# U tiles at other addresses, small loads issued behind the projection weights, keys turned after block 0's output rows

**Trace summary.** The page is one execution under the profiler, slowest core; times in us unless marked ns, Lnnn a source line. Parts: engine busy times, 40 slices in busy tenths (PEclk is TensorE's granted clock), DMA queues, the critical chain, the costliest instruction groups (busy, mean ns, idle before and its releaser), DMA issues.

```text
span 3072.0 us, 28072 instructions
## 1 busy us (share of the span) xinstructions
PE 1804.3 (59%) x9033; PEld 912.8 (30%) x9033; DVE 1960.1 (64%) x5181; ACT 407.8 (13%) x1087; POOL 1977.8 (64%) x2119
## 2 busy tenths in 40 slices
PE   6975766664666767456666654455555555554335
PEld 3743434331333334223333321122222221211001
DVE  1278666666666765566665566677777777777442
ACT  1022010012201001121010111011101111110001
POOL 0146666666666666676666667777777777776775
PEclk9987878876778788777888775667677667666557
DMA  9779999999999999999999999999999999999998
GB/s 335 288 278 384 404 402 392 403 405 409 398 403 397 404 404 397 408 400 403 403 395 402 399 410 402 390 409 410 406 404 395 410 409 401 408 402 392 406 409 328
DMA packets 374319, 1206.15 MB, mean 393 GB/s; under 512 B 38461, under 2 KB 86993, under 8 KB 374174
## 3 DMA queue, kind: packets, MB, share of 16 engines
q0 software_dynamic: 298336, 1083.61, 89.3%
q1 hardware_dynamic: 70798, 117.86, 10.7%
q10 hardware_dynamic: 5040, 2.90, 0.4%
HBM read 1195.46 MB, written 8.76 MB: 392 GB/s over the span
## 4 chain that ended last, share of the span: by engine, by line
DMA 45%; POOL 20%; PE 14%; DVE 10%; issue 9%; ACT 1%; ACTq 1%; POOLq 0%; DVEq 0%
DMA v_all<-in_expert_v_dram,v_idx 21%; DMA wide<-in_expert_u_dram,u_idx 15%; POOL v_all L1335 10%; DMA u_rows<-in_expert_u_dram,u_idx 8%; PE ps_y L2113 7%; POOL wide L1323 6%; POOL u_rows L1323 3%; DVE wide L1810 3%; DVE u_rows L1810 2%; PE ps_a L2055 1%; PE ps_n L582 1%; PE ps_m L582 1%; DVE pick L1767 1%; PE ps_m L654 1%; ACT h2T L1450 1%
## 5 line engine op out<-in xcount | busy, mean ns | idle before, releaser
L2113 PE MATMUL ps_y<-v_all,spread 128*32 128x512 f32 x4032 | 809.3, 944 | 1080.1 <-DMA v_all<-in_expert_v_dram,v_idx 1067.6
L1335 POOL DMA_INDIRECT v_all<-in_expert_v_dram,v_idx x1008 | 954.2, 947 | 546.2 <-PE ps_y L2113 277.9
L1810 DVE CUSTOM_DVE_ANT_0 wide<-wide,ps_x 128x1024 f32<-128x1024 f32 x684 | 826.8, 1219 | 586.2 <-DMA wide<-in_expert_u_dram,u_idx 554.3
L1323 POOL DMA_INDIRECT wide<-in_expert_u_dram,u_idx x684 | 649.8, 950 | 232.9 <-issue 163.2
L2113 PEld LDWEIGHTS ps_y<-v_all,spread 128*32 128x32 f32 x4032 | 159.3, 145 | 1507.1 <-issue 1484.0
L1810 DVE CUSTOM_DVE_ANT_0 u_rows<-u_rows,ps_x 128x1024 f32<-128x1024 f32 x340 | 411.9, 1219 | 292.4 <-DMA u_rows<-in_expert_u_dram,u_idx 277.0
L1323 POOL DMA_INDIRECT u_rows<-in_expert_u_dram,u_idx x340 | 322.8, 949 | 117.7 <-issue 78.4
L2055 PE MATMUL ps_a<-wide,h2T 128*128 128x256 f32 x1024 | 269.3, 421 | 8.2 <-ACT h2T L1450 6.3
L2055 PEld LDWEIGHTS ps_a<-wide,h2T 128*128 128x128 f32 x1024 | 212.3, 214 | 114.1 <-issue 72.2
L1923 PE MATMUL ps_m<-hT,w_ring 128*128 128x256 f32 x768 | 194.2, 409 | 0.0
L1923 PEld LDWEIGHTS ps_m<-hT,w_ring 128*128 128x128 f32 x768 | 156.1, 210 | 48.5 <-issue 27.1
(11 more groups left out here) (326 smaller groups left out, 1841.7 us busy)
## 6 DMA issues: line engine op xcount, KB each, us to landing
w_ring<-in_w_in_dram SPq DMA_DIRECT2D x60, 512.0 KB, 10.6
v_all<-in_w_ada_dram SPq DMA_DIRECT2D x20, 1024.0 KB, 8.4
v_all<-in_expert_v_dram,v_idx POOLq DMA_INDIRECT x1008, 10.0
w_ring<-in_w_out_dram SPq DMA_DIRECT2D x24, 512.0 KB, 10.6
wide<-in_expert_u_dram,u_idx POOLq DMA_INDIRECT x684
wide<-in_w_in_dram SPq DMA_DIRECT2D x5, 2048.0 KB, 21.4
wide<-in_w_q_dram SPq DMA_DIRECT2D x4, 2048.0 KB, 15.7
out_rows<-in_x_prompt_dram SPq DMA_DIRECT2D x13, 512.0 KB, 6.7
```

The costliest lines, as they stand in the source:

```text
L1323: pool.indirect_dma_start(u_rows[g % URING][:, :], None, t["expert_u"][0], bass.IndirectOffsetOnAxis(ap=idx, axis=0)).then_inc(u_landed[g ...
L1335: pool.indirect_dma_start(home[:, :], None, t["expert_v"][0], bass.IndirectOffsetOnAxis(ap=idx, axis=0)).then_inc(landed, 16)
L1810: dve.tensor_tensor_reduce(rows[:, :], rows[:, :], x, 1.0, 0.0, ALU.mult, ALU.add, acc).then_inc(done, 1)
L2113: last = pe.matmul(ps_y[32 * j:32 * j + 32, c * HALF:(c + 1) * HALF], spread[n % 2][:, 32 * m:32 * m + 32], homes[j][0][:, c * HALF:(c + 1 ...
```

**Starting point.**

| | before |
|---|---|
| median of 3 runs (lowest to highest), us | 3072.79 (3072.71 to 3074.43) |
| profiled execution, us | 3074.09 |
| its span, us | 3072.0 |
| granted TensorE clock, mean share of full speed | 0.748 |
| busy: TensorE matmuls / VectorE / GpSimd / ScalarE | 59% / 64% / 64% / 13% |
| moved by DMA | 1206.15 MB, mean 393 GB/s |
| chain that ended last | DMA 45%, GpSimd 20%, TensorE 14%, VectorE 10%, issue 9% |
| indirect gathers into V / wide / u_rows tiles | 1008 / 684 / 340 |

**Reference program.**

```python
sh1, sc1, gt1, sh2, sc2, gt2 = ada_params(c, w_ada, b_ada)      # silu(c) @ w_ada + b_ada, in six parts
h = rms_norm(x, g_pre_mix) * (1 + sc1) + sh1
p = h @ w_in                                                    # columns b, c, h, u, v
yc, conv_state = short_conv_mixer(b_gate, c_gate, hc, conv_prefix, conv_w)
ys, v_rows = chunk_sgu(u, v, sgu_norm_g, w_s, b_s)
x = x + gt1 * rms_norm(concat(yc, ys) @ w_out, g_post_mix)
h2 = rms_norm(x, g_pre_ffn) * (1 + sc2) + sh2
x = x + gt2 * rms_norm(peer_ffn(h2, ...), g_post_ffn)

# peer_block, for each row: 8 heads, 16 experts of each
q = (xb @ w_q).reshape(tb, 8, 2, 128)
s = einsum('thpc,hpkc->thpk', q, sub_keys)
...                                                             # the best 16 of the sums of two top-16 lists
act = gelu(einsum('tkd,td->tk', expert_u[expert], xb))
return einsum('tk,tkd->td', softmax(cv) * act, expert_v[expert])
```

**Modification.** Four things. (1) `u_rows` is allocated right behind `w_ring`, ahead of `dev_z`, so that its tiles start at multiples of 64 bytes; they now cover memory that the opening still uses, and the fifth U gather waits until the last modulation row is stored. (2) Of the small loads that ScalarE's queue issued early, all but the first two modulation biases, the first gain and the sample rows move to SyncE's queue, behind the projection weights and ahead of the keys: 32 issues. VectorE waits for them before the third modulation row. (3) The four groups of key transposes move from between the projections to the place behind block 0's output rows, into `ps_ada`; ScalarE copies two groups and VectorE two. (4) The four matmul groups of the last modulation row, two of which stood ahead of the first head, all come after the first head's scores.

```diff
-    c_rows = scaled = h2_in
+    c_rows = h2_in
+    scaled = hT[:, 0:KD // 2, :].rearrange("p k n -> p (k n)")
...
-        KEYS_AT = {("m", 0): 0, ("c", 1): 1, ("h", 1): 2, ("b", 1): 3}
...
             for kind in "vchbu":
                 load_group(kind)
+            sp.wait_ge(b_landed, 16 * 2 * QUADS)
+            for j in range(QUADS):
+                all_rows, rows, cols = slice(Q * j, Q * j + Q), slice(Q * j, Q * j + NS), slice(j * P, (j + 1) * P)
+                sp.dma_start(ada_b[all_rows, 2 * PER:2 * MODS, :], quad(t["b_ada"][0:1, :], j)[:, 2 * PER:2 * MODS, :]
+                             .to_broadcast([Q, 2 * MODS - 2 * PER, P])).then_inc(b_landed, 16)
+                for n, name in ((1, "g_post_mix"), (2, "g_pre_ffn")):
+                    sp.dma_start(gains[all_rows, n, :, :], quad(t[name][0:1, :], j).to_broadcast([Q, PER, P])
+                                 ).then_inc(b_landed, 16)
+                sp.dma_start(before[rows, :, :], t["state_conv"][0][:, :, cols]).then_inc(b_landed, 16)
...
+                sp.dma_start(w00[all_rows, :], t["w_s"][0:1, j, 0, 0:1].to_broadcast([Q, 1])).then_inc(b_landed, 16)
+                sp.dma_start(b0[all_rows, :], t["b_s"][0:1, j, 0:1].to_broadcast([Q, 1])).then_inc(b_landed, 16)
             sp.wait_ge(cT_done, 1)
...
-            act.wait_ge(loaded, 16 * 6 * QUADS)
+            act.wait_ge(loaded, 16 * QUADS)
             square(s_x[:, :, :], s_x1, 0)
...
+            def turn_keys(r):
+                if r == 0:
+                    pe.wait_ge(keys_landed, 32)
+                    pe.wait_ge(ada_added, GATE2)
+                if r >= 2:
+                    pe.wait_ge(keys_copied, r - 1)
+                for a in range(4):
+                    c = 4 * (r % 2) + a
+                    last = pe.transpose(ps_ada[r % 2][:, a * P:(a + 1) * P], key_rows[r // 2][:, c * P:(c + 1) * P], ident[:, :])
+                last.then_inc(keys_turned, 1)
...
+            dve.wait_ge(b_landed, 16 * 10 * QUADS)
             add_bias(GATE1)
...
     w_ring = [sb(f"w_ring{i}", [P, KD // 2, 2 * P]) for i in range(2)]
+    u_rows = spare + [sb(f"u_rows{s}", [P, D]) for s in range(URING - 1, len(spare) - 1, -1)][::-1]
     dev_z = sb("dev_z", [P, 2 * (2 + PASS)])
...
-    u_rows = spare + [sb(f"u_rows{s}", [P, D]) for s in range(URING - 1, len(spare) - 1, -1)][::-1]
...
         def gather_u(g, idx):
 
+            if g == len(spare):
+                pool.wait_ge(gate2_stored, 16 * 4)
...
         opening["out_std"]()
+        opening["keep_keys"](0)
+        opening["keep_keys"](1)
         opening["sums_squared"]()
         opening["x1_std"]()
...
         opening["block_x1"]()
+        opening["keep_keys"](2)
+        opening["keep_keys"](3)
...
+        opening["turn_keys"](0)
+        opening["turn_keys"](1)
         opening["sample_sums"]()
-        opening["gate2"](0)
-        opening["gate2"](1)
+        opening["turn_keys"](2)
+        opening["turn_keys"](3)
         opening["total"](1)
         turn(0)
         queries(0)
         opening["total"](2)
         turn_queries(0)
+        pe.wait_ge(opening["keys_copied"], 4)
         scores(0)
-        opening["gate2"](2)
-        opening["gate2"](3)
+        for n in range(4):
+            opening["gate2"](n)
         for f, of in head_parts(1):
             f(of)
         rows_back(0)
```

More of the change, by code:

```diff
@@ L321, in sync @@
                 load_group(kind)
+            sp.wait_ge(b_landed, 16 * 2 * QUADS)
[7 more added lines that the diff above has]
+                sp.dma_start(before[rows, :, :], t["state_conv"][0][:, :, cols]).then_inc(b_landed, 16)
+                sp.dma_start(conv_w[all_rows, :, :].rearrange("p c k -> p (c k)"),
+                             t["conv_w"][0:1, cols, :].rearrange("a c k -> a (c k)").to_broadcast([Q, 3 * P])
+                             ).then_inc(b_landed, 16)
+                sp.dma_start(s_gain[all_rows, :], t["sgu_norm_g"][0:1, cols].to_broadcast([Q, P])).then_inc(b_landed, 16)
+                sp.dma_start(w00[all_rows, :], t["w_s"][0:1, j, 0, 0:1].to_broadcast([Q, 1])).then_inc(b_landed, 16)
+                sp.dma_start(b0[all_rows, :], t["b_s"][0:1, j, 0:1].to_broadcast([Q, 1])).then_inc(b_landed, 16)
             sp.wait_ge(cT_done, 1)
@@ L438, in scalar @@
             for j in range(QUADS):
-                act.dma_start(ada_b[Q * j:Q * j + Q, :, :], quad(t["b_ada"][0:1, :], j).to_broadcast([Q, 2 * MODS, P])
-                              ).then_inc(b_landed, 16)
+                act.dma_start(ada_b[Q * j:Q * j + Q, 0:2 * PER, :], quad(t["b_ada"][0:1, :], j)[:, 0:2 * PER, :]
+                              .to_broadcast([Q, 2 * PER, P])).then_inc(b_landed, 16)
             act.wait_ge(c_landed, 32)
@@ L443, in scalar @@
             for j in range(QUADS):
-                for n, name in enumerate(("g_pre_mix", "g_post_mix", "g_pre_ffn")):
-                    act.dma_start(gains[Q * j:Q * j + Q, n, :, :], quad(t[name][0:1, :], j).to_broadcast([Q, PER, P])
-                                  ).then_inc(b_landed, 16)
+                act.dma_start(gains[Q * j:Q * j + Q, 0, :, :], quad(t["g_pre_mix"][0:1, :], j).to_broadcast([Q, PER, P])
+                              ).then_inc(b_landed, 16)
             act.wait_ge(const_done, CONSTS)
             for j in range(QUADS):
[L449 to L453, removed]
+                act.dma_start(s_x[Q * j:Q * j + NS, :, :], quad(t["x_sample"].rearrange("b l d -> (b l) d"), j)
                               ).then_inc(loaded, 16)
-                act.dma_start(s_gain[all_rows, :], t["sgu_norm_g"][0:1, cols].to_broadcast([Q, P])).then_inc(loaded, 16)
-                act.dma_start(w00[all_rows, :], t["w_s"][0:1, j, 0, 0:1].to_broadcast([Q, 1])).then_inc(loaded, 16)
-                act.dma_start(b0[all_rows, :], t["b_s"][0:1, j, 0:1].to_broadcast([Q, 1])).then_inc(loaded, 16)
                 if j in (1, 2):
@@ L498, in keep_keys @@
                 act.wait_ge(keys_turned, r + 1)
-                nc.scalar.activation(keysT[:, 4 * r:4 * r + 4, :], ps_wsT, ACT.Copy).then_inc(keys_copied, 1)
+                nc.scalar.activation(keysT[:, 4 * r:4 * r + 4, :], ps_ada[r % 2][:, :].rearrange("p (a c) -> p a c", a=4), ACT.Copy
+                                     ).then_inc(keys_copied, 1)
             keep_c(0)
-            keep_keys(0)
             keep_c(1)
-            for r in (1, 2, 3):
-                keep_keys(r)
             act.wait_ge(projected, 5)
@@ L530, in x1_squared @@
                 square(s_x1[:, :, :], s_h2, 2)
-            return {"out_std": out_std, "sums_squared": sums_squared, "x1_std": x1_std, "x1_squared": x1_squared, "root": root,
+            return {"keep_keys": keep_keys, "out_std": out_std, "sums_squared": sums_squared, "x1_std": x1_std, "x1_squared": x1_squared, "root": root,
                     "own": own}
@@ L661, in between @@
                 nonlocal pair
[L662 to L670, removed]
                 if (kind, i) in SAMPLE_AT:
@@ L673, in between @@
                         pe.wait_ge(row_step, SAMPLE_HT)
-                    if SAMPLE_AT[kind, i] == "c":
-                        pe.wait_ge(keys_copied, 4)
                     sample(SAMPLE_AT[kind, i])
@@ L748, in tensor @@
             out_rows_of(0, ps_n, o_done)
-            return {"sample_sums": sample_sums, "gate2": gate2, "total": total, "rows_of_1": rows_of_1}
+            return {"sample_sums": sample_sums, "gate2": gate2, "total": total, "rows_of_1": rows_of_1, "turn_keys": turn_keys,
+                    "keys_copied": keys_copied}
         def vector(dve):
@@ L827, in vector @@
                 dve.tensor_scalar(diag[:, j, :], ident[:, :], xstat[:, j, 2:3], None, ALU.mult).then_inc(diag_done, 1)
-            dve.wait_ge(b_landed, 64 * QUADS)
+            dve.wait_ge(b_landed, 16 * 2 * QUADS)
             add_bias(SHIFT1)
@@ L837, in vector @@
                                   feature[:, 0, k:k + 1], ALU.mult, ALU.add).then_inc(hT_done, 1)
-            dve.wait_ge(loaded, 16 * 6 * QUADS)
+            dve.wait_ge(loaded, 16 * QUADS)
             dve.wait_ge(root_done, 1)
@@ L851, in vector @@
             v_scale()
-            dve.wait_ge(loaded, 16 * (6 * QUADS + 3))
+            dve.wait_ge(loaded, 16 * (QUADS + 3))
             gated_z(0)
@@ L904, in block_x1 @@
             def block_x1():
-                dve.wait_ge(keys_copied, 4)
                 dve.wait_ge(ostd_done, 1)
@@ L912, in block_x1 @@
                 dve.wait_ge(x1std_done, 1)
+                dve.wait_ge(keys_copied, 2)
                 step(dve.reciprocal(r1[:, 0:1], x1stat[:, 1:2]))
@@ L931, in sample_h2, with keep_keys @@
                 assert own.n == SAMPLE_H2
+            def keep_keys(r):
+                dve.wait_ge(keys_turned, r + 1)
+                dve.tensor_copy(keysT[:, 4 * r:4 * r + 4, :], ps_ada[r % 2][:, :].rearrange("p (a c) -> p a c", a=4)
+                                ).then_inc(keys_copied, 1)
             def gate2_row():
                 add_bias(GATE2)
```

(2 more changed lines are left out.)

**Effect.** New time over old: 1.0032, so close to no change.

The changed kernel takes 3083.9 us (median of 7 runs, 3080.49 to 3085.56) against 3073.4 us (median of 7 runs, 3072.71 to 3075.18): 10.5 us slower, ratio 1.0032 with a 95% interval of 1.0022 to 1.0042. The profiled execution took 3082.86 us, its span is 3081.0 us, 9.0 us above the span before, at a mean granted clock of 0.743.

What follows compares the result with a forecast made beforehand. From the first gathers on, it took the kernel to be moving expert rows, with DMA engines at 9 tenths in every slice. 3073 less 5 us (alignment) less 1 us (opening) gave 3067 us, in 3048 to 3078 us.

Steps and rivals of the forecast that it cites:

- The alignment gives 5 us, 17 at most.: U gathers into u_rows: aligned tiles gain 5 us; at most 17 us, within 0.05 us for each of 340 gathers.
- The bound from the profile: Expert-row gathers: VectorE idles 0.81 us before either kind of product, leaving at most 17 us for the tiles' place.
- The wait for the last small load, until 39.89 us, hides nearly nothing, and fewer packets ahead of the weights bring the first projection forward by some us.: Opening: TensorE works on a modulation weight until 40.28 us anyway; fewer small packets may start the first projection some us earlier.
- Most of that is given back at the ninth modulation weight; with the key turns and the later work the opening gains 1 us.: Opening: TensorE catches up with the weight issued at 63.86 us and waits; net of all opening terms, 1 us gained.
- The sum: Opening: earlier first projection mostly given back, about 3 us saved on keys, later work against it; 1 us gained.
- The rival that the prediction named: Weights' queue: 32 issues of some 0.45 us put modulation weights 10 us later, alignment worth nothing, 3080 us; slower: chance 0.15.
- Taking the key turns out of the projections saves about 3 us.: Opening's projections: removing the keys' four turns, with 0.60 and 0.69 us of waiting for the copy, saves about 3 us.
- The key copies cost 0.7 us and two gate groups 1.9 us, and part of it hides behind a full DMA queue.: Behind block 0's output rows: copies show 0.7 us, gate groups delay head 1 by 1.9 us; later full queue hides part.
- The fifth gather waits for a store.: End of the opening: the fifth gather waits for a store, counted against the gain without a size of its own.

**Why the prediction was wrong.**

The prediction said 3067 us, 6 us faster, in 3048 to 3078 us, slower with a chance of 0.15. Measured: 3083.9 us, 10.5 us slower. The main cause: 32 small loads, most of which take 0.42 to 0.45 us to issue, were put on SyncE's queue between the projection weights and the next modulation weights. The queue spent 22.5 us on them (46.38 to 68.86 us; 7.2 us of it the first two waiting behind the weights, 15.2 us the other thirty), the next modulation weight left at 70.00 us instead of 63.86 us, the DMA engines fell to 59 GB/s from 64 to 70 us where they had moved 333 GB/s, and TensorE stood 9.21 us waiting for a weight that it had got without a wait before. With these loads moved alone the kernel took 3079.0 us, 5.1 us more than before; with these loads alone put back on ScalarE's queue in the changed kernel it took 3077.7 us, 6.2 us less than the changed kernel, and with them issued late, but by ScalarE's queue, 3079.4 us, 4.5 us less. The second, smaller cause is the moved key turns and gate groups: with them alone moved the kernel took 3076.8 us, 2.4 us more than before, by an interval that just includes no loss.

Step by step:

- *The alignment gives 5 us, 17 at most.* It gives nothing that the runs can show. With the two tiles alone moved to multiples of 64 bytes the ratio to before was 0.9998 (0.9989 to 1.0007); with nearly all tiles moved off them it was 0.9999 (0.999 to 1.0008). The bound from the profile, equal waits of 0.81 us before either kind of product, was right, and the 5 us had no row behind it. The Trainium skill, "DMA: Bandwidth & Descriptors", section "How a descriptor splits into AXI transactions", says that a transaction starts only at a multiple of 256 bytes, that the bytes fetched ahead of an unaligned start cost beats too, and that a beat is 32 bytes. Taken over from the bytes fetched to the place that a gather writes, this would make one beat more of some 133 for a 4 KB row in the kernel with nearly all tiles moved, where the wide and V tiles start 160 bytes beyond such a multiple instead of 128. As an estimate from that page and the 1.4 us that a gather takes on average (2884.4 us / 2,032), that is 0.01 us for each of 1,350 gathers, or 14 us. The interval of the measured ratio leaves room for 2.5 us of loss (0.0008 of the time), and the measurement decides.
- *The wait for the last small load, until 39.89 us, hides nearly nothing, and fewer packets ahead of the weights bring the first projection forward by some us.* Right, and more than was counted: 6.71 us (38.19 us instead of 44.90 us; with the small loads put back, 44.91 us).
- *Most of that is given back at the ninth modulation weight; with the key turns and the later work the opening gains 1 us.* This is the step that failed, by its size: the opening lost 9.02 us instead of gaining 1 us. All of the lead and 5.92 us more were lost by block 0's output rows: 2.69 us of it up to the sample matmuls behind the 9.21 us stall (94.76 us, before 92.07 us), and the rest with a second wait, of 3.03 us, which the moved key turns bring (next step). The sum assumed that the same bytes would flow in another order. But an issue takes the queue 0.42 to 0.45 us however small the load, and 0.68 to 0.82 us for the convolution state: the last 30 of them took from 53.62 to 68.86 us, all 32 carry about 1 MB, and the outstanding weights drain in the meantime. The rival that the prediction named, modulation weights 10 us later and an end at 3080 us, had this mechanism; the ninth weight left 6.1 us later and the time came out 3.9 us above that, with the moved keys and gate groups added. The trace before pointed there: 32 issues of 0.45 us are 14 us of queue time ahead of that weight, and no row set anything against them.
- *Taking the key turns out of the projections saves about 3 us.* It saved nothing. The turns had filled a wait for a weight: without them, in the changed kernel with the small loads put back, TensorE waits 2.99 us instead of 0.61 us for it, and comes out with a lower clock (0.66 from 97 to 102 us; before, 1.00 from 95 to 103 us), so there the output rows start 1.45 us later than before.
- *The key copies cost 0.7 us and two gate groups 1.9 us, and part of it hides behind a full DMA queue.* The sizes were right (0.48 us and 1.70 us), the hiding wasn't: block 1's output rows started 9.02 us late and the span grew by 9.0 us. ScalarE takes head 1's scores before it converts head 0's indices, so the first gather too waits for the gate groups: the copy that releases it came 1.24 us after head 0's expert numbers were ready (196.21 us against 194.97 us), before it came at once. With the keys and gate groups moved alone the kernel took 3076.8 us, 2.4 us more than before, ratio 1.0008 (0.9999 to 1.0017).
- *The fifth gather waits for a store.* It left 0.31 us after the end of the fourth in the profiled execution. With keys and gate groups moved, the kernels with and without this wait and the new tile addresses differed by 0.95 us, less than their scatter.

What is not settled: the changed kernel scatters over 5 us and the two made from it by moving the small loads over 7 us, where before scatters over 4 us, and with the loads late on ScalarE's queue the median (3079.4 us) lies 4 us over its profiled execution. The cause of that scatter wasn't tried. Nor is it settled where the 1.6 us lie that the two parts (5.1 us and 3.8 us) leave of the 10.5 us.

**What to carry to other kernels.**

Count the issues, not the bytes, before moving small loads onto the queue that feeds the weights: number of loads times the time of one issue is the hole in the stream, and it hurts when it is longer than what is outstanding: here 15 us of issues from 53.62 us on, against transfers that still moved 385 GB/s from 56 to 58 us and only 158 GB/s from 60 to 62 us. Work that seems to stand in a critical engine's way may be filling a wait that is there anyway; look at what the engine waits for next before taking it out. And a placement rule for tiles is tested cheaply by padding both ways, once to repair the few and once to spoil the many.

**What the runs showed of the hardware.**

- An issue of a small load on SyncE's queue mostly took 0.42 to 0.45 us, for 128 KB as for 0.1 KB; 32 in a row let the DMA engines fall to a share of 0.21 and 59 GB/s from 64 to 70 us, where the kernel before had 1.13 and 333 GB/s.
- A gather of 4 KB rows into a tile 32 bytes beyond a multiple of 64 showed no extra cost over one into a tile at a multiple: 0.81 us of waiting for each, and ratios of 0.9998 (0.9989 to 1.0007) and 0.9999 (0.999 to 1.0008) with the addresses changed in either direction.
- A wait of 3 us in otherwise dense TensorE work was followed by matmuls at a lower clock, here in the changed kernel with the small loads put back on ScalarE's queue: eight gating matmuls in 1.74 us instead of 1.16 us, 64 sample matmuls in 2.97 us instead of 1.95 us, the granted clock at 0.66 over 97 to 102 us. The Trainium skill, "TensorE: Matmul & The Clock Gate", Part 1, says that the throttled state is the default and activity releases it; by that rule, the trace agrees: the kernel before, busy through this part with a wait of 0.61 us, stayed at 1.00.
